# Backward pass of layer 0: squares, norms and transposes of the next block moved to the front of a block, and each state step put in front of the next scan

## The chip, the cores and the metric

The kernel runs as one program on the 8 cores of one Trainium2 chip. Each core works alone on half of one of four sequences (a core of a pair has the sequence reversed); nothing is exchanged between them during the run. The time is device microseconds of the slowest core. A core has five engines with queues of their own: TensorE (PE), VectorE (DVE), ScalarE (ACT), GpSimd (POOL) and SyncE (SP, which here only issues DMAs). They meet through semaphores: an instruction waits until counts that others raise are reached, and everything behind it on its own engine waits with it.

## The reference

Two layers over 8192 latent and 256 context tokens of width 1024. Layer 0 is a gated linear attention in both directions, layer 1 a gated recurrence. The part that matters here, for each direction of layer 0:

```python
h = modulate(rms_norm(x, norm_pre[i]), sh, scl)
q, k, v, g, lr_f, lr_b = jnp.split(h @ w_in, splits, axis=-1)
log_a = jax.nn.log_sigmoid(lr @ w + bias) / GLA_GATE_NORM
# per chunk:
cum = jnp.cumsum(gc, axis=2)
o_inter = (qc * jnp.exp(cum)) @ state
state = state * jnp.exp(last) + (kc * jnp.exp(last - cum)).T @ vc
```

## The kernel before, in words

Layer 0 has two stages. The first, which the change touches, runs backward over the sequence in 17 blocks (`NBLK`): block 0 holds the context (2 tiles of 128 tokens), each other one 4 tiles (512 tokens). For each block it makes values, keys, queries and decays, stores them for the second stage, and carries the backward state `SF` from chunk to chunk. The second stage and layer 1 follow, each a block of code with an end of its own; the change leaves them alone but for one wait in layer 1.

For a tile of block i the steps are: load of x into `XT` (4 buffers, line 348); `square` on ScalarE (the sum of squares, line 564); `rstd` on GpSimd, for two tiles at once (lines 409 and 411); `norm` on VectorE, into `XN` (2 buffers, so a norm waits until the transpose two tiles back has landed, line 631); `trans` on SP, a DMA transpose of `XN` into `HT`, followed by the load of the tile four further on (lines 355, 348). For a block: `mod` on VectorE (8 instructions over `HT`, line 643, when all its transposes have landed); `mlr`, TensorE's small product for the gates (line 496); `lr` (VectorE, line 672); four value products (line 472), each copied by ScalarE to `VV` (`vals`, 525); four gate products (463), each followed by exponential and logarithm on ScalarE (`exps`, 534 and 536), the cumulative sum on VectorE (`scan`, 620), and two more exponentials on ScalarE (`dec1`, `dec2`, lines 544 to 552); four key or query groups on TensorE (`keyq`, 484) and their products with the decays on VectorE (`mult`, 659, in four pairs).

The states of block i - 1 run inside block i, at most four: TensorE's product `kv` (448, which waits for the state before it), VectorE's `state` (601, four instructions, which wait for the GpSimd product before it), GpSimd's `state16` (419, the state times its decay, as bf16 in `SBT`), and SP's store of it (`put_state`, 360). TensorE takes a state between its value products.

All orders are written out by hand, one list per engine. SP works in this order in each block: four transposes of the keys of block i - 1 (`kk`, 376), the stores `qk_s` (2 MB), `v_s` (1 MB) and `h_s` (1 MB, the block's own `HT` after `mod`), and then state stores and the transposes of block i + 1. The blocks are a loop: `mod` of block i + 1 stands in block i between the `mult` pairs, so that TensorE can begin block i + 1 with `mlr`.

Of the kernel before, what the change touches and what calls it, by code (L numbers as in the profile page):

```python
# [16 lines left out]
NBLK = NB + 1  # L17
# [46 lines left out]
def _build(counts):  # L64
# [275 lines left out]
    with nc.Block() as block:  # L340
        @block.sync
        def _(sp):
# [24 lines left out]
            for i in range(NBLK + 1):  # L367
                ms = kvs(i - 1)
# [20 lines left out]
                if i == 0:  # L389
                    sp.wait_ge(*sb_ok.at("zero"))  # L390
                    sp.dma_start(out=sb_s[1], in_=SBT[1].rearrange("p a b -> p (a b)")).then_inc(*sb_st.tick("zero"))
                for k in range(4):
                    if k < len(ms):
                        put_state(ms[k])
                    if i + 1 < NBLK and k in (0, 2):
                        trans(i + 1, k)
                        trans(i + 1, k + 1)
            for s in (qk_st, v_st, h_st, sb_st):
                for w in s.ends():
                    sp.wait_ge(*w)  # L400
# [2 lines left out]
        def _(pool):  # L403
# [19 lines left out]
            rstd(0, 0)  # L423
            for i in range(NBLK + 1):
                ms = kvs(i - 1)
                if len(ms) > 0:
                    state16(ms[0])
                if i + 1 < NBLK:
                    rstd(i + 1, 0)
                for m in ms[1:3]:  # L430
                    state16(m)
                if i + 1 < NBLK:
                    rstd(i + 1, 1)
                for m in ms[3:]:
                    state16(m)

        @block.tensor
# [77 lines left out]
        def _(act):  # L515
# [51 lines left out]
            square(0, 0)  # L567
            square(0, 1)
            for i in range(NBLK):
                vals(i, 0)  # L570
                exps(i, 0)
                vals(i, 1)
                exps(i, 1)
                dec1(i, 0)
                vals(i, 2)
                dec2(i, 0)
                exps(i, 2)
                dec1(i, 1)
                square(i + 1, 0)
                dec2(i, 1)  # L580
                square(i + 1, 1)
                vals(i, 3)
                exps(i, 3)
                square(i + 1, 2)
                dec1(i, 2)
                square(i + 1, 3)
                dec2(i, 2)
                dec1(i, 3)
                dec2(i, 3)

        @block.vector
        def _(dve):
# [73 lines left out]
            for i in range(NBLK):  # L666
                ms = kvs(i - 1)
                dve.wait_ge(*ps[4].at(("lr", i)))
                if i:
                    dve.wait_ge(*ps[4].at(("gate", i - 1, 3)))  # L670
                    dve.wait_ge(*ps[5].at(("gate", i - 1, 3)))
                dve.tensor_scalar(LR[:, 0:nti(i) * 128], bank(4)[:, 0:nti(i) * 128], GROW[:, 2:3], None, ALU.add
                                  ).then_inc(*lr_ok.tick(i))
                scan(i, 0)
                scan(i, 1)
                for m in ms[0:1]:
                    state(m)
                scan(i, 2)
                for m in ms[1:2]:
                    state(m)  # L680
                norm(i + 1, 0)
                norm(i + 1, 1)
                scan(i, 3)
                for m in ms[2:3]:
                    state(m)
                mult(i, 0, 0)
                norm(i + 1, 2)
                norm(i + 1, 3)
                mult(i, 0, 1)
                for m in ms[3:4]:  # L690
                    state(m)
                mod(i + 1)
                mult(i, 1, 0)
                mult(i, 1, 1)
# [727 lines left out]
    with ExitStack() as st:  # L1422
# [56 lines left out]
        with nc.Block() as block:  # L1479
# [184 lines left out]
            def _(dve):  # L1664
# [9 lines left out]
                for s in range(NS):  # L1674
# [20 lines left out]
                    if 0 <= u < NV:  # L1695
# [5 lines left out]
                        dve.scalar_tensor_tensor(TI[:, pr, 0:N], TI[:, pr, 0:N], 1.0, Q[:, pr, 0:N], ALU.add, ALU.mult  # L1701
                                                 ).then_inc(*t_ok.tick(("n", u, "t")))
                        dve.wait_ge(*t_ok.at(("n", u, "t")))
                        for e in range(2):
                            co = 2 * up + e
                            dve.scalar_tensor_tensor(TI[:, co, 0:N], tp(ZC, u, 2 * RZ)[:, e, 0:N], LVT[:, 0, co:co + 1],  # L1706
# [115 lines left out]
```

## Time and profile before

| | us |
|---|---|
| median of 3 runs | 3214.97 (3204.93 to 3386.08) |
| profiled execution | 3201.81 |
| span of its slowest core (core 3) | 3200.1 |
| spans of cores 0 to 7 | 3168.0, 3164.9, 3186.2, 3200.1, 3180.3, 3151.5, 3185.1, 3198.1 |
| mean granted TensorE clock of core 3, as a share of 2.4 GHz | 0.892 |
| busy over the whole span, core 3 | PE 74%, DVE 68%, ACT 55%, POOL 35% |

The busy shares are means over stages with different limits. The stage of the change begins at 172 us and ends about 975 us after the start; its blocks can be told apart in the trace by the one `lr` instruction in each.

### The profile page before, as it was taken

Reading aid. Unit: us, or ns where it says so; the run is one execution under the profiler, and the core shown is the slowest. Engines: PE = TensorE matmul, PEld = TensorE weight load, DVE = VectorE, ACT = ScalarE, POOL = GpSimd, SP = SyncE. Lnnn points to the kernel's source line nnn. Section 1 sums busy time; section 2 is a strip of 40 time slices with the busy share of each in tenths; the row PEclk is TensorE's granted clock in tenths of the full one; section 3 lists DMA queues with packets and bytes.
Section 4 is the critical chain, followed back from the end, with each engine's and each line's share of the span. In section 5 each row is a group of like instructions: output and inputs, shape, how many; then the busy total and the mean of one; then the engine's idle time right before and its main releaser. Section 6 shows DMA issues by size and latency. Waiting matters only on the chain. (4 is left out here: it accounts for less than half of the span.)

```text
span 3200.1 us, 42967 instructions; the slowest of 8 cores (3151.5 to 3200.1 us)
## 1 busy us (share of the span) xinstructions
PE 2380.4 (74%) x11064; PEld 1060.0 (33%) x11064; DVE 2165.5 (68%) x2795; ACT 1768.8 (55%) x2960; POOL 1127.1 (35%) x1140
## 2 busy tenths in 40 slices
PE   4757877787776868999995867779999961465655
PEld 0123333333333434555553323234444420122222
DVE  0136667767674547667674688777778784799996
ACT  0034654565443535666662666667667673977771
POOL 2001211221122435555553334332322232255656
PEclk8879999999988889999997989899999985677777
DMA  9745766666649999999994100011444436556764
GB/s 244 213 132 160 202 194 182 203 203 195 187 136 255 208 220 285 282 278 291 284 257 110 42 21 20 14 30 58 149 166 152 152 142 160 178 188 228 224 200 161
DMA packets 477318, 560.40 MB, mean 175 GB/s; under 512 B 301068, under 2 KB 311564, under 8 KB 477076
## 3 DMA queue, kind: packets, MB, share of 16 engines
q1 hardware_dynamic: 463000, 535.90, 58.2%
q0 software_dynamic: 14080, 21.76, 4.1%
q8 instruction: 96, 1.57, 0.2%
q14 instruction: 142, 1.16, 0.1%
HBM read 303.77 MB, written 202.26 MB: 158 GB/s over the span
## 5 line engine op out<-in xcount | busy, mean ns | idle before, releaser
L905 PE MATMUL ps<-wout,ogt 128*128 128x512 bf16 x1056 | 266.0, 398 | 81.1 <-DVE ty L1016 42.4
L419 POOL TENSOR_TENSOR sbt<-sf,elb 128x1024 bf16<-128x1024 f32 x65 | 123.8, 1905 | 555.9 <-DVE sf L601 481.9
L1199 PE MATMUL ps<-hl,win 128*128 128x512 bf16 (+1 forms) x1360 | 317.5, 379 | 1.6 <-DVE hl L1339 1.6
L1590 PE MATMUL ps<-wo,hg 128*128 128x512 bf16 x640 | 184.1, 448 | 138.6 <-DVE hg L1692 81.7
L1161 POOL CAST zc<-zc 128x1024 bf16<-128x1024 f32 (+1 forms) x85 | 98.6, 1160 | 524.8 <-DVE zc L1378 493.7
L484 PE MATMUL ps<-ht,wq 128*128 128x512 bf16 (+1 forms) x1088 | 240.7, 378 | 49.8 <-DVE qk L659 49.8
L1231 PE MATMUL ps<-zh,diag 128*128 128x512 bf16 (+1 forms) x680 | 181.4, 416 | 126.3 <-POOL zh L1167 113.5
L525 ACT CAST vv<-ps 128x1024 bf16<-128x1024 f32 x66 | 66.6, 1010 | 363.4 <-PE ps L472 363.4
L472 PE MATMUL ps<-wq,ht 128*128 128x512 bf16 x1056 | 263.2, 406 | 1.0 <-DVE qk L659 1.0
L620 DVE TENSOR_TENSOR_SCAN cb<-cm,eb 128x1024 f32<-128x1024 bf16 (+1 forms) x72 | 160.7, 2236 | 152.3 <-ACT eb L536 152.3
L867 PE MATMUL ps<-wgp,lh 128*128 128x512 bf16 x1056 | 242.9, 384 | 18.5 <-DMA lh<-h_s 18.5
L1289 ACT CAST zh<-ps 128x512 bf16<-128x512 f32 (+1 forms) x170 | 97.2, 571 | 258.8 <-PE ps L1199 247.1
L1412 DVE TENSOR_TENSOR_SCAN hb<-ra,hc,ti 128x512 f32<-128x512 f32 (+1 forms) x170 | 217.6, 1321 | 0.0
L982 ACT ACTIVATE s16f<-sf,elf 128x256 bf16<-128x256 f32 x260 | 110.9, 497 | 187.5 <-DVE sf L1028 187.0
L1016 DVE SCALAR_TENSOR_TENSOR ty<-ps,rsy,gpl 128x1024 f32<-128x1024 f32 x66 | 84.7, 1284 | 183.8 <-POOL rsy L837 183.8
L1213 PE MATMUL ps<-zc,wgb 128*128 128x512 bf16 (+1 forms) x680 | 176.2, 377 | 28.1 <-ACT ra L1302 22.5
L1199 PEld LDWEIGHTS ps<-hl,win 128*128 128x128 bf16 x1360 | 135.7, 100 | 159.3 <-issue 14.0
L1181 POOL TENSOR_TENSOR qq<-ra 128x1024 f32<-128x1024 f32 (+1 forms) x85 | 166.2, 1955 | 53.2 <-ACT ra L1318 51.6
L1396 DVE SCALAR_TENSOR_TENSOR ti<-ti,qq 128x1024 f32<-128x1024 f32 (+1 forms) x85 | 118.7, 1396 | 95.5 <-ACT qq L1330 95.5
L905 PEld LDWEIGHTS ps<-wout,ogt 128*128 128x128 bf16 x1056 | 102.5, 101 | 205.1 <-issue 117.4
L1559 POOL TENSOR_TENSOR hf<-hf,hbl 128x1024 f32<-128x1024 f32 x40 | 107.2, 2680 | 166.5 <-DVE hc L1718 161.0
L484 PEld LDWEIGHTS ps<-ht,wq 128*128 128x128 bf16 x1088 | 106.1, 100 | 175.1 <-issue 61.9
(153 smaller groups left out, 5470.3 us busy)
## 6 DMA issues: line engine op xcount, KB each, us to landing
lqk<-qk_s SPq DMA_DIRECT2D x66, 512.0 KB, 5.9
xt<-x SPq DMA_DIRECT2D x64, 512.0 KB, 5.2
qk_s<-qk SPq DMA_DIRECT2D x16, 2048.0 KB, 7.7
lx<-x SPq DMA_DIRECT2D x64, 512.0 KB, 7.1
aw<-ada_w SPq DMA_DIRECT2D x12, 2048.0 KB, 18.1
zc_s<-zc SPq DMA_DIRECT2D x40, 512.0 KB, 2.8
hb_s<-hb SPq DMA_DIRECT2D x40, 512.0 KB, 2.6
zcf<-zc_s SPq DMA_DIRECT2D x40, 512.0 KB, 5.4
```

The source lines that it names most:

```text
L419: pool.tensor_tensor(SBT[m % 2], SF, ELB[:, :, kid(m):kid(m) + 1].broadcast_to([128, 4, 256]), ALU.mult).then_inc(*sb_ok.tick(m))
L472: m = pe.matmul(bank(p + hf), HT[i % 2][:, tt, dc, :], WQ[:, dc, hf * 512:(hf + 1) * 512], start=dc == 0, stop=dc == 7)
L484: m = pe.matmul(bank(p + h2)[:, 0:nt * 128], WQ[:, dc, c0:c0 + 128], HT[i % 2][:, 0:nt, dc, :], start=dc == 0, stop=dc == 7)
L620: m = dve.tensor_tensor_scan(o, CM[:, s], l, 0.0, ALU.mult, ALU.add)
L867: m = pe.matmul(bank(hf), LH[j % RL][:, dc, :], WGP[:, dc, hf * 512:(hf + 1) * 512], start=dc == 0, stop=dc == 7)
L905: m = pe.matmul(bank(2 + hf), OGT[j % 2][:, vc, :], WOUT[:, vc, hf * 512:(hf + 1) * 512], start=vc == 0, stop=vc == 7)
L1181: pool.tensor_tensor(Q[:, 2 * (u % 5):2 * (u % 5) + 2, 0:N], a, a, ALU.mult).then_inc(*aa_ok.tick(u))
L1199: m = pe.matmul(bank(e)[:, 0:N], WIN[:, dc, ct * 128:(ct + 1) * 128], hview(i)[:, dc, :], start=dc == 0, stop=dc == 7)
L1213: m = pe.matmul(bank(b0 + g)[:, 0:N], WGB[g][:, dt, p, e * 128:(e + 1) * 128], tp(ZC16, u, 4)[:, dt, 0:N], start=dt == 0, stop=dt == 1)
L1231: m = pe.matmul(bank(2 + e)[:, 0:N], DIAG[:, ct, j, :], ZH[i % 2][:, ct, j + 1:j + 1 + N], start=j == 0, stop=j == 3)
L1412: dve.tensor_tensor_scan(tp(HB, u, 4)[:, e, 0:N][:, ::-1], A[:, co, 0:N][:, ::-1], TI[:, co, 0:N][:, ::-1], HC[:, 1, co:co + 1], ALU.mult, ...
L1590: m = pe.matmul(bank(b0 + hf), HG[i % 2][:, ct, tt * 128:(tt + 1) * 128], WO[:, ct, hf * 512:(hf + 1) * 512], start=ct == 0, stop=ct == NC ...
```

## The change

On SP, the transposes of tiles 0 and 1 of the next block come before the first state store, tiles 2 and 3 before the second. On GpSimd, `rstd` of the next block's first pair comes before the first `state16`, that of the second pair before the second. On ScalarE, squares 0 and 1 of the next block open a block, 2 and 3 follow the second exponentials. On VectorE, norms 0 and 1 open a block, norms 2 and 3 follow scan 2, and each state stands in front of the scan after it, the last one in front of `mod`. TensorE's order is the same. In layer 1, VectorE also waits for the load of `ZC` that it is about to read.

```diff
                 for k in range(4):
+                    if i + 1 < NBLK and k < 2:
+                        trans(i + 1, 2 * k)
+                        trans(i + 1, 2 * k + 1)
                     if k < len(ms):
                         put_state(ms[k])
-                    if i + 1 < NBLK and k in (0, 2):
-                        trans(i + 1, k)
-                        trans(i + 1, k + 1)
...
                 ms = kvs(i - 1)
+                if i + 1 < NBLK:
+                    rstd(i + 1, 0)
                 if len(ms) > 0:
                     state16(ms[0])
                 if i + 1 < NBLK:
-                    rstd(i + 1, 0)
-                for m in ms[1:3]:
-                    state16(m)
-                if i + 1 < NBLK:
                     rstd(i + 1, 1)
-                for m in ms[3:]:
+                for m in ms[1:]:
                     state16(m)
...
             for i in range(NBLK):
+                square(i + 1, 0)
+                square(i + 1, 1)
                 vals(i, 0)
                 exps(i, 0)
                 vals(i, 1)
                 exps(i, 1)
+                square(i + 1, 2)
+                square(i + 1, 3)
                 dec1(i, 0)
...
-                square(i + 1, 0)
                 dec2(i, 1)
-                square(i + 1, 1)
                 vals(i, 3)
                 exps(i, 3)
-                square(i + 1, 2)
                 dec1(i, 2)
-                square(i + 1, 3)
...
+                norm(i + 1, 0)
+                norm(i + 1, 1)
                 scan(i, 0)
-                scan(i, 1)
                 for m in ms[0:1]:
                     state(m)
-                scan(i, 2)
+                scan(i, 1)
                 for m in ms[1:2]:
                     state(m)
-                norm(i + 1, 0)
-                norm(i + 1, 1)
-                scan(i, 3)
+                scan(i, 2)
+                norm(i + 1, 2)
+                norm(i + 1, 3)
                 for m in ms[2:3]:
                     state(m)
+                scan(i, 3)
                 mult(i, 0, 0)
-                norm(i + 1, 2)
-                norm(i + 1, 3)
                 mult(i, 0, 1)
...
                         dve.wait_ge(*t_ok.at(("n", u, "t")))
+                        dve.wait_ge(*zl_in.at(("n", u)))
```

VectorE, an ordinary block, from its `lr` on, before the change (`cb` is written by a scan, `sf` by a state, `xn` by norms, `qk` by a `mult` pair, `ht` by `mod`):

```order
L672 TENSOR_SCALAR lr<-ps,grow 128x512
L620 SCALAR_TENSOR_TENSOR cb<-cm,eb 128x1024 x2
L601 SCALAR_TENSOR_TENSOR sf<-sf,elb,ps 128x256 x4
L620 SCALAR_TENSOR_TENSOR cb<-cm,eb 128x1024
L601 SCALAR_TENSOR_TENSOR sf<-sf,elb,ps 128x256 x4
L631 TENSOR_SCALAR xn<-xt,rs 128x1024 x2
L620 SCALAR_TENSOR_TENSOR cb<-cm,eb 128x1024
L601 SCALAR_TENSOR_TENSOR sf<-sf,elb,ps 128x256 x4
L659 TENSOR_TENSOR qk<-ps,eb 128x2x4x128 x2
L631 TENSOR_SCALAR xn<-xt,rs 128x1024 x2
L659 TENSOR_TENSOR qk<-ps,cb 128x2x4x128 x2
L601 SCALAR_TENSOR_TENSOR sf<-sf,elb,ps 128x256 x4
```

The same place after the change, from the first norms behind `lr` (line numbers are two lower there):

```order
L629 TENSOR_SCALAR xn<-xt,rs 128x1024 x2
L618 SCALAR_TENSOR_TENSOR cb<-cm,eb 128x1024
L599 SCALAR_TENSOR_TENSOR sf<-sf,elb,ps 128x256 x4
L618 SCALAR_TENSOR_TENSOR cb<-cm,eb 128x1024
L599 SCALAR_TENSOR_TENSOR sf<-sf,elb,ps 128x256 x4
L618 SCALAR_TENSOR_TENSOR cb<-cm,eb 128x1024
L629 TENSOR_SCALAR xn<-xt,rs 128x1024 x2
L599 SCALAR_TENSOR_TENSOR sf<-sf,elb,ps 128x256 x4
L618 SCALAR_TENSOR_TENSOR cb<-cm,eb 128x1024
L657 TENSOR_TENSOR qk<-ps,eb 128x2x4x128 x2
L657 TENSOR_TENSOR qk<-ps,cb 128x2x4x128 x2
L599 SCALAR_TENSOR_TENSOR sf<-sf,elb,ps 128x256 x4
```

The first norm pair has moved from behind the second state to right behind `lr`, the second from between the `mult` pairs to behind scan 2, and a state now stands ahead of each of the scans 1, 2 and 3. In both, `mod` and the last two `mult` pairs follow.

SP, the same block, from the store of `h_s` on, before:

```order
L387 DMA h_s<-ht 128x4x1024
L360 DMA sb_s<-sbt 128x1024
L355 DMA_TRANSPOSE ht<-xn 128x8x128
L348 DMA xt<-x 128x1024
L355 DMA_TRANSPOSE ht<-xn 128x8x128
L348 DMA xt<-x 128x1024
L360 DMA sb_s<-sbt 128x1024 x2
L355 DMA_TRANSPOSE ht<-xn 128x8x128
```

And after:

```order
L387 DMA h_s<-ht 128x4x1024
L355 DMA_TRANSPOSE ht<-xn 128x8x128
L348 DMA xt<-x 128x1024
L355 DMA_TRANSPOSE ht<-xn 128x8x128
L348 DMA xt<-x 128x1024
L360 DMA sb_s<-sbt 128x1024
L355 DMA_TRANSPOSE ht<-xn 128x8x128
```

The first two transposes and the loads of x behind them no longer stand behind the first state store (`sb_s`) but directly behind the large stores; the second two stand behind one state store, not three.

## Rows read from the trace of the kernel before

**Rows 1.** One line of code, L672: count, durations, first and last start; cores 3, 7.

```profile
L672 DVE TENSOR_SCALAR lr<-ps,grow x17: 486/742/750, 188.0 to 915.8; 128x512 bf16<-128x512 f32 x16, 128x256 bf16<-128x256 f32 x1
...
L672 DVE TENSOR_SCALAR lr<-ps,grow x17: 484/743/752, 194.6 to 913.6; 128x512 bf16<-128x512 f32 x16, 128x256 bf16<-128x256 f32 x1
```

**Rows 2.** Timeline, VectorE, core 3: start, duration, instruction; the second block's `lr`.

```profile
226.56 0.75 DVE L672 TENSOR_SCALAR lr<-ps,grow 128x512 bf16<-128x512 f32 x1 [1.67 <-PE ps L496]
```

**Rows 3.** Timeline, VectorE, quiet block; in brackets idle time before, and its releaser.

```profile
504.97 0.74 DVE L672 TENSOR_SCALAR lr<-ps,grow 128x512 bf16<-128x512 f32 x1
510.01 2.29 DVE L620 TENSOR_TENSOR_SCAN cb<-cm,eb 128x1024 f32<-128x1024 bf16 x1 [4.30 <-ACT eb L536]
...
519.04 2.89 DVE L620 TENSOR_TENSOR_SCAN cb<-cm,eb 128x1024 f32<-128x1024 bf16 x1 [1.42 <-ACT eb L536]
...
527.20 2.28 DVE L620 TENSOR_TENSOR_SCAN cb<-cm,eb 128x1024 f32<-128x1024 bf16 x1
529.40 1.62 DVE L601 SCALAR_TENSOR_TENSOR sf<-sf,elb,ps 128x256 f32<-128x256 f32 x4
530.95 2.34 DVE L659 TENSOR_TENSOR qk<-ps,eb 128x1024 bf16<-128x1024 f32 x2
534.49 1.42 DVE L631 TENSOR_SCALAR xn<-xt,rs 128x1024 bf16<-128x1024 f32 x2 [1.20 <-POOL rs L411]
...
542.49 2.67 DVE L643 TENSOR_SCALAR ht<-ht,gv,modt 128x512 bf16<-128x512 bf16 x8 [2.76 <-DMA ht<-xn]
545.08 2.35 DVE L659 TENSOR_TENSOR qk<-ps,eb 128x1024 bf16<-128x1024 f32 x2
...
549.61 0.74 DVE L672 TENSOR_SCALAR lr<-ps,grow 128x512 bf16<-128x512 f32 x1
```

**Rows 4.** Timeline, ScalarE, same block: third logarithm; a square and its read.

```profile
517.81 1.06 ACT L536 ACTIVATE eb<-eb 128x1024 f32<-128x1024 f32 x1
...
519.83 1.04 ACT L564 ACTIVATE jk<-xt 128x1024 bf16<-128x1024 f32 x1
520.78 0.18 ACT L564 ACTIVATION_READ_ACCUMULATOR jk<-xt 128x1 f32 x1
```

**Rows 5.** Timeline, GpSimd, same block: the first state product.

```profile
517.88 1.90 POOL L419 TENSOR_TENSOR sbt<-sf,elb 128x1024 bf16<-128x1024 f32 x1 [20.43 <-DVE sf L601]
```

**Rows 6.** Timeline, TensorE, same block: `mlr`.

```profile
545.42 1.89 PE L496 MATMUL ps<-ht,wq 128*128 128x512 bf16 x8 [3.49 <-DVE ht L643]
```

**Rows 7.** Timeline, SP's queue, same block: start and duration of the issue.

```profile
511.46 1.09 SPq L387 DMA_DIRECT2D h_s<-ht  x1
519.86 0.33 SPq L360 DMA_DIRECT2D sb_s<-sbt  x1
...
526.80 1.22 SPq L355 DMA_TRANSPOSE ht<-xn  x1
...
528.72 1.22 SPq L355 DMA_TRANSPOSE ht<-xn  x1
```

**Rows 8.** DMA issues of narrow windows, in that order; last column us to landing.

```profile
h_s<-ht SPq DMA_DIRECT2D x1, 1024.0 KB, 13.5
...
sb_s<-sbt SPq DMA_DIRECT2D x1, 256.0 KB, 5.7
...
ht<-xn SPq DMA_TRANSPOSE x1, 3.1
...
ht<-xn SPq DMA_TRANSPOSE x1, 4.7
```

**Rows 9.** Timeline, the last transition, core 3: `mod` and GpSimd's product.

```profile
907.08 4.26 DVE L643 TENSOR_SCALAR ht<-ht,gv,modt 128x512 bf16<-128x512 bf16 x8
...
907.21 2.04 POOL L419 TENSOR_TENSOR sbt<-sf,elb 128x1024 bf16<-128x1024 f32 x1 [5.68 <-DVE sf L601]
```

**Rows 10.** Windows: length, busy us of PE, PEld, DVE, ACT, POOL, granted clock, DMA share, GB/s.

```profile
359.30:362.70 3.40, 1.86 (x5) 0.73 (x6) 3.40 (x6) 0.00 (x0) 0.00 (x0) 0.50 0.00 0
362.70:366.10 3.40, 3.40 (x10) 1.18 (x8) 3.07 (x4) 0.00 (x0) 0.00 (x0) 0.50 0.00 0
```

## The prediction

> **What bounds the kernel now.** The change lies in one stage, the backward pass of layer 0, so I read the engines there in order of time, not the page's shares. The tile `lr` is written once per block, so its seventeen instructions mark the blocks: on core 3, the slowest, they start from 188.0 to 915.8, on core 7 from 194.6 to 913.6 [rows 1]. The first block (two tiles) takes 226.56 - 188.0 = 38.5 us [rows 1, 2]; the other fifteen average (915.8 - 226.56) / 15 = 45.95 us on core 3 and, if its first block is as long, (913.6 - 194.6 - 38.5) / 15 = 45.4 us on core 7.
>
> In a quiet block, 504.97 to 549.61, the period is 44.64 us [rows 3]. From here times in a block count from its `lr` at 504.97. The reader should look at what ends each VectorE wait. Scans wait for ScalarE. The norms wait for GpSimd, since `rstd` stands behind state products in its queue (1.20 us before the norm pair at 534.49). The change of `ht` waits 2.76 us for the last transpose (`DMA ht<-xn`) [rows 3]. TensorE then waits 3.49 us for `ht` [rows 6]. So the loop is: late norms, late transposes, `mod`, the last `mult` pair, `lr`. No engine is full.
>
> Two other things matter. The DMAs of SP land in the order of issue: `h_s`, issued at 511.46, lands 13.5 us later, at 20.0 in the block, because `qk_s` and `v_s` (3 MB) are ahead of it; `sb_s`, only 256 KB, issued at 519.86, needs 5.7 us and lands 0.6 us behind `h_s` [rows 7, 8]. And GpSimd's state product holds VectorE up: the scan at 519.04 took 2.89 instead of 2.28 us, beside a product that ran from 517.88 to 519.78 [rows 3, 5].
>
> **The change, part by part.** No instruction is added in layer 0, all are moved.
>
> *Norms 0 and 1 to the block's start.* Their squares now run on ScalarE while it waits for the first value product, and `rstd` is ready before `lr`. VectorE is idle there: its first scan could only start at 510.01, 4.3 us after `lr`. 1.4 us goes into that gap: cost 0. If the gap were gone, 1.4 us per block.
>
> *Squares 2 and 3 ahead of `dec1(0)`.* They cost ScalarE 2 x (1.04 + 0.18 for the read of the sum) = 2.4 us in front of the third logarithm, which ended at 518.87 [rows 4]: scan 2 is ready at 14.07 + 2.4 = 16.5 instead of 14.07. With state 1 before it and GpSimd's product of 1.90 us beside it, I have it end at 19.2. This is hidden as long as something later holds the block, which is the next item.
>
> *Transposes 0 and 1 directly behind `h_s`.* SP issued `h_s` until 512.55, so it issues them at about 7.6 and, 1.9 us later as there, 9.5 rather than at 21.8 and 23.7 [rows 7]. They do not land early: they queue behind 4 MB of stores, until 20.0. The trace has no transpose in that place. In the quiet block transpose 0 lands at 526.80 + 3.1 = 529.9 and transpose 1, with one load of x between, at 528.72 + 4.7 = 533.4, 3.5 us apart [rows 7, 8]. For transpose 0 behind `h_s` I take 1.1 us, between `sb_s`'s 0.6 and half of 3.5. So they land at 21.1 and 24.6. Bounds: 14.2 if they passed the stores (9.5 + 4.7), 27.0 if transpose 0 also took 3.5. I take 24.6, since `sb_s` shows the order kept.
>
> *Norms 2 and 3 behind scan 2.* Each reuses the `xn` buffer of a transpose two back: norm 2 waits until 21.1, norm 3 until 24.6, and **everything behind them on VectorE waits too**. This new wait, 1.9 + 2.7 us, is what is late next. Behind it stands, from start-to-start distances [rows 3]: norm 3 0.7; state 2 1.55; scan 3 2.2; first two `mult` pairs 4.53 (as from 545.08 to 549.61); state 3 1.55; `mod` 2.59; last two pairs 4.53. Sum 17.65.
>
> *State 3 now stands directly in front of `mod`.* Before, `mod` waited for the DMA while GpSimd's product ran. Now they start together. The trace has that once per core, in the last transition, where no x load delays the transposes: `mod` at 907.08 took 4.26 us beside a product that started at 907.21 (2.04 us) [rows 9], 4.26 - 2.67 = 1.59 us more. So the chain is 19.24 us, and the period 24.6 + 0.1 + 19.24 = **43.9 us**. The Trainium skill ("SBUF — State Buffer", Who interferes with whom) says that a VectorE operation in a two-port mode, or with two SBUF inputs, and a GpSimd operation that reads SBUF exclude each other for the whole instruction, whoever starts first. By that rule `mod` pays up to 1.9 us, 0.3 us more per block, or 4 us in all; the row decides for 1.59.
>
> *TensorE's clock.* TensorE idles longer. Its fourth gate product waits for ScalarE until some 2.4 us later than before, at about 16, and two key/query groups (8 matmuls take 1.89 us [rows 6], 16 some 3.7) behind it end near 23.7. The third waits for the first `mult` pair, 24.7 + 0.7 + 1.55 + 2.2 + 2.27 = 31.4. Before, its longest pause was the 3.49 us. In the trace the granted clock was 0.50 (1.2 GHz) from 359.30 to 366.10 around a pause: TensorE was busy for only 1.86 of the first 3.40 us, so back at work at 360.84, and had half speed for another 5.3 us [rows 10]. The last two groups, 7.4 us from 31.5 on, then end at 38.9 plus half of what is spent at half speed, at most 3.4 if that lasts 6.8 us; the last `mult` pair needs them at 41.6. So 0 to 0.7 us; I take 0.2. In return the blocks stretched by a low clock (45.95 against 44.64 on average) lose most of that stretch, as the value products no longer set the pace. Period 44.1.
>
> *The wait for `zl_in` in layer 1.* The tile is loaded seven steps ahead, and TensorE has waited three steps earlier for `z16`, the load issued just before it: 0; if not hidden, 45 waits.
>
> *Sum.* Thirteen ordinary blocks: core 3 13 x (45.95 - 44.1) = 24 us, core 7 13 x (45.4 - 44.1) = 17 us. The three others are estimates. First block: no stores ahead and transposes early: 7 us (bounds 3 and 10). Second: its stores are those of two tiles, so the transposes land near 19.7, and the path over ScalarE holds at about 39.7: 4.5. Last transition: no x load between the transposes, and `mod`'s 1.59 was already in before: 3.5. Core 3 gains 39, core 7 about 32 (3 for its last transition), and core 7 becomes the slowest: 3198.1 - 32 = 3166 us of span. The profiled execution took 3201.8 us with a span of 3200.1, so 3168. It lies 0.4% below the median of 3214.97; in the terms of such medians I say **3170 us**.
>
> **Rivals.**
> 1. *The queue does not hold.* Transposes land by 19, norms 2 and 3 do not wait. Then scan 3 runs at about 21.8, when ScalarE has the last logarithm (16.3 for the third, and a round of five instructions of some 1.05 us [rows 4] behind it), and the period is near 39.2 (21.8 + 2.2 + 4.53 + 1.55 + 4.18 + 4.53, and a bit): on core 7 13 x 6.2 = 81 and 14.5 more, **3105 us**. Against it: `sb_s` and `h_s` [rows 8].
> 2. *`mod` escapes the collision* (GpSimd's product waits for VectorE instead): period 42.5, 21 us less, **3150 us**. Against: rows 9.
> 3. *The lock hits scan 3 too.* State 2 is now directly before scan 3. At 907.08 and 907.21 VectorE's next instruction began 0.13 us ahead of the product [rows 9], so the scan, one long instruction, should be first and make the product wait, which costs nothing, as state 3 comes 4.5 us behind the scan. If the product wins, 1.9 us per block: period 46.0, 3170 + 25 = **3195 us**.
> 4. *Slower: transposes queue in full.* If each takes its 4.7 us one after the other, they land at 24.7 and 29.4 and the period is 48.8: on core 7 13 x 3.4 = 44 us lost, 14.5 gained, **3230 us**. It decides from a landing of 27.0 on (13 x 1.1 = 14.5 lost), just the upper bound above. Against: 3.5 us between the two with a load between.
> 5. *No change*: gains in one wait given back in the next on all blocks, **3208 us**, between profiled execution and median; for it speaks that the new waits (4.6 us) are as long as the removed ones (2.76 + 1.20).
>
> **How the numbers follow.** Forecast 0.55 (its own range 3150 to 3190); rival 1 0.12; rival 2 0.10; rival 3 0.10; rival 4 0.06; rival 5 0.07. Leaving out a part of rivals 1 and 4 gives 3115 to 3215. A measurement of this kernel tells about 2% (64 us) from no change, so below 3151 counts as faster: rival 1, half of rival 2 and a bit of the forecast, 0.20. Slower than 3279: 0.02, and 0.01 for the unforeseen. Within 2%: 0.77.
>
> **What would show it.** Right: `lr` starts every 43 to 45 us; norm 3 (the second of the pair behind scan 2) waits for `DMA ht<-xn` until about 24.6; `mod` takes about 4.26 us with no DMA wait; the products beside scan 1 and 3 start late, not the scans; granted clock 0.50 in a slice of most blocks near 30 to 36. Wrong: a period under 41 (the queue) or over 46 (lock at scan 3, or landings past 27). The forecast fails first at the landing of transpose 1: each us of it is a us per block, 13 us in all.

## The result, and the profile after

| | before | after |
|---|---|---|
| median in the comparison, us | 3209.95 (3200.5 to 3386.08) | 3162.74 (3150.86 to 3167.0) |
| ratio, 95% interval | | 0.9844 [0.9817, 0.9871] |
| profiled execution, us | 3201.81 | 3167.0 |
| span of the slowest core, us | 3200.1 (core 3) | 3165.2 (core 6) |
| first to last `lr`, mean of 8 cores (lowest to highest) | 718.9 (705.5 to 727.8) | 672.9 (670.4 to 676.5) |
| last `lr` to the end of the span, mean of 8 cores | 2268.6 (2253.3 to 2284.5) | 2273.5 (2254.2 to 2297.4) |

The kernel is 1.6% faster, about 47 us between the medians, where 45 had been forecast (3214.97 to 3170). In some executions the cores of one die or of both show a lower granted clock and the whole takes some per cent longer; the ratios leave these out, the medians and ranges hold them, and without the one among the four before (3386.08) the median before is 3204.93, 42 us above the kernel after. The last two rows are worked out for each core from the first and last start of `lr` and from its span. The changed stage is 46.0 us shorter. They also show that the slowest core's span says this badly: core 6 gained 721.7 - 671.8 = 49.9 us in the stage, but its rest was 2297.4 us, 13 us longer than any core's rest before.

The change in the stage stands clear of its spread: three other profiles of the same stage code, which the experiments with the `zl_in` wait below give, have 724.0, 723.0 and 720.2 us.

One line of code, L670 (`lr`), on cores 3, 6 and 7 after; it answers to [rows 1]:

```profile
L670 DVE TENSOR_SCALAR lr<-ps,grow x17: 484/744/752, 193.8 to 866.2; 128x512 bf16<-128x512 f32 x16, 128x256 bf16<-128x256 f32 x1
...
L670 DVE TENSOR_SCALAR lr<-ps,grow x17: 484/735/751, 196.0 to 867.8; 128x512 bf16<-128x512 f32 x16, 128x256 bf16<-128x256 f32 x1
...
L670 DVE TENSOR_SCALAR lr<-ps,grow x17: 484/734/751, 191.8 to 864.2; 128x512 bf16<-128x512 f32 x16, 128x256 bf16<-128x256 f32 x1
```

On core 6 the sixteen distances between `lr` starts are 29.3 us (block 0), 40.1, then 42.3 to 44.1 (mean 43.15), and 41.4 for the last. On the same core before they were 38.2, 43.9, then 44.9 to 46.9 (mean 45.76), and 44.7.

The timeline of VectorE, core 6, one ordinary block (start, duration, instruction; in brackets the idle time before it and its releaser); it answers to [rows 3]:

```profile
525.05 0.74 DVE L670 TENSOR_SCALAR lr<-ps,grow 128x512 bf16<-128x512 f32 x1
525.71 1.40 DVE L629 TENSOR_SCALAR xn<-xt,rs 128x1024 bf16<-128x1024 f32 x2
531.24 2.29 DVE L618 TENSOR_TENSOR_SCAN cb<-cm,eb 128x1024 f32<-128x1024 bf16 x1 [4.13 <-ACT eb L534]
...
535.01 2.29 DVE L618 TENSOR_TENSOR_SCAN cb<-cm,eb 128x1024 f32<-128x1024 bf16 x1
539.17 1.66 DVE L599 SCALAR_TENSOR_TENSOR sf<-sf,elb,ps 128x256 f32<-128x256 f32 x4 [1.87 <-POOL sbt L419]
542.25 2.89 DVE L618 TENSOR_TENSOR_SCAN cb<-cm,eb 128x1024 f32<-128x1024 bf16 x1 [1.43 <-ACT eb L534]
546.47 0.75 DVE L629 TENSOR_SCALAR xn<-xt,rs 128x1024 bf16<-128x1024 f32 x1 [1.33 <-DMA ht<-xn]
549.24 0.75 DVE L629 TENSOR_SCALAR xn<-xt,rs 128x1024 bf16<-128x1024 f32 x1 [2.01 <-DMA ht<-xn]
549.90 1.65 DVE L599 SCALAR_TENSOR_TENSOR sf<-sf,elb,ps 128x256 f32<-128x256 f32 x4
551.47 2.28 DVE L618 TENSOR_TENSOR_SCAN cb<-cm,eb 128x1024 f32<-128x1024 bf16 x1
...
559.75 4.25 DVE L641 TENSOR_SCALAR ht<-ht,gv,modt 128x512 bf16<-128x512 bf16 x8
...
568.45 0.73 DVE L670 TENSOR_SCALAR lr<-ps,grow 128x512 bf16<-128x512 f32 x1
```

Read it from the two `xn` rows. Norm 2 starts 21.42 us and norm 3 24.19 us into the block, both released by the landing of a transpose. Behind norm 3 VectorE never pauses: 568.45 - 549.24 = 19.21 us to the next `lr`. So the block is 24.19 + 19.21 = 43.4 us. Everything ahead of the two norms has slack.

The view of waits of VectorE in the stage, before on core 7 and after on core 6 (total us, times, longest):

```profile
DVE cb L620 <- ACT eb L536: 133.4, 49, 6.8
DVE ht L643 <- DMA ht<-xn: 42.9, 15, 4.0
DVE xn L631 <- POOL rs L411: 33.9, 30, 3.3
```

```profile
DVE cb L618 <- ACT eb L534: 98.9, 38, 5.2
DVE xn L629 <- DMA ht<-xn: 43.3, 23, 3.2
DVE sf L599 <- POOL sbt L419: 20.5, 11, 1.9
...
DVE ht L641 <- DMA ht<-xn: 1.9, 1, 1.9
```

The 42.9 us that `mod` waited for the DMA have gone to norms 2 and 3 (43.3 us); over the eight cores it is 38.5 to 46.1 us before and 40.9 to 50.6 after. What is really gone is the wait for `rs` (33.9 us) and a part of that for ScalarE. New are a state's wait for GpSimd and a longer `mod`: 4.26 us on average in the 104 ordinary blocks of the eight cores (13 on each), where it was 2.68.

GpSimd, core 6, same block, where [rows 5 and 9] had 1.90 and 2.04 us:

```profile
535.34 3.65 POOL L419 TENSOR_TENSOR sbt<-sf,elb 128x1024 bf16<-128x1024 f32 x1 [15.43 <-DVE sf L599]
...
551.82 3.63 POOL L419 TENSOR_TENSOR sbt<-sf,elb 128x1024 bf16<-128x1024 f32 x1 [8.82 <-DVE sf L599]
560.09 2.14 POOL L419 TENSOR_TENSOR sbt<-sf,elb 128x1024 bf16<-128x1024 f32 x1 [4.64 <-DVE sf L599]
```

The products that start 0.3 us behind scan 1 (535.01) and scan 3 (551.47) are recorded 1.7 us longer, while the scans keep 2.29 and 2.28 us. The one beside `mod` takes 2.14 us and `mod` 4.25: there it is VectorE that pays, and it pays in one of the eight instructions. They start 0.32 us apart and take 0.40 or 0.41 us each, but for the third, the first to start after the product (560.09):

```profile
560.39 1.99 DVE L641 TENSOR_SCALAR ht<-ht,gv,modt 128x512 bf16<-128x512 bf16 x1
```

In all 104 ordinary blocks just one of the eight is held like this, the third in 97 and the fourth in 7.

SP's queue, core 6, same block (start and duration of the issue); it answers to [rows 7]:

```profile
532.48 1.08 SPq L387 DMA_DIRECT2D h_s<-ht  x1
533.75 8.51 SPq L355 DMA_TRANSPOSE ht<-xn  x1
...
543.73 1.64 SPq L355 DMA_TRANSPOSE ht<-xn  x1
```

And the DMA issue of `h_s` in that block (KB, us to landing), as in [rows 8]:

```profile
h_s<-ht SPq DMA_DIRECT2D x1, 1024.0 KB, 13.3
```

`h_s` lands at 532.48 + 13.3 = 545.8, 20.7 us into the block, and norm 2, which waits for transpose 0, starts 0.7 us later. The issue of transpose 0 alone holds SP for 8.51 us, against 1.22 in [rows 7] (6.15 to 9.40 us over the 104 ordinary blocks, against 1.22 to 1.25 before), so transpose 1 is issued at 18.7 in the block.

TensorE, core 6, the four key/query groups in two pairs, the last pair behind `mult`, and the granted clock around them (windows: length, busy us of PE, PEld, DVE, ACT, POOL, clock, DMA share, GB/s):

```profile
541.89 7.07 PE L482 MATMUL ps<-ht,wq 128*128 128x512 bf16 x32
...
556.15 8.69 PE L482 MATMUL ps<-ht,wq 128*128 128x512 bf16 x32 [3.60 <-DVE qk L657]
564.67 1.89 PE L494 MATMUL ps<-ht,wq 128*128 128x512 bf16 x8
```

```profile
554.00:558.00 4.00, 1.85 (x5) 0.74 (x6) 4.00 (x4) 3.82 (x6) 1.45 (x1) 0.50 0.88 297
```

The first two groups take 7.07 us, the last two 8.69, where the first part runs at 0.50 of the clock (1.2 GHz) behind a pause of 3.60 us. Here it costs the block nothing: VectorE goes from `mod` through the last two `mult` pairs to `lr` without a pause, and `mlr`, which ends at 566.56, is done before `lr` at 568.45.

### The profile page after: what moved, and what is told of

The parts are those of the page before. It is cut to its first block and busy times, and to the rows that moved or that the text cites. A ratio compares the mean times of both kernels' runs of the same rounds, so it can differ in the third digit from the quotient of the medians.

```text
span 3165.2 us, 43012 instructions; the slowest of 8 cores (3122.9 to 3165.2 us)
## 1 busy us (share of the span) xinstructions
PE 2398.3 (76%) x11064; PEld 1066.7 (34%) x11064; DVE 2166.3 (68%) x2795; ACT 1774.9 (56%) x2960; POOL 1179.5 (37%) x1140
## 5 line engine op out<-in xcount | busy, mean ns | idle before, releaser
L419 POOL TENSOR_TENSOR sbt<-sf,elb 128x1024 bf16<-128x1024 f32 x65 | 173.4, 2667 | 476.9 <-DVE sf L599 400.3
L482 PE MATMUL ps<-ht,wq 128*128 128x512 bf16 (+1 forms) x1088 | 274.7, 418 | 47.5 <-DVE qk L657 47.5
L470 PE MATMUL ps<-wq,ht 128*128 128x512 bf16 x1056 | 251.9, 394 | 0.3 <-DVE qk L657 0.2
L1197 PEld LDWEIGHTS ps<-hl,win 128*128 128x128 bf16 x1360 | 135.5, 100 | 158.9 <-issue 13.3
L1179 POOL TENSOR_TENSOR qq<-ra 128x1024 f32<-128x1024 f32 (+1 forms) x85 | 166.4, 1958 | 52.8 <-ACT ra L1316 51.3
L482 PEld LDWEIGHTS ps<-ht,wq 128*128 128x128 bf16 x1088 | 114.8, 107 | 199.1 <-issue 125.2
```

What stands on the lines that cost most here:

```text
L419: pool.tensor_tensor(SBT[m % 2], SF, ELB[:, :, kid(m):kid(m) + 1].broadcast_to([128, 4, 256]), ALU.mult).then_inc(*sb_ok.tick(m))
L470: m = pe.matmul(bank(p + hf), HT[i % 2][:, tt, dc, :], WQ[:, dc, hf * 512:(hf + 1) * 512], start=dc == 0, stop=dc == 7)
L482: m = pe.matmul(bank(p + h2)[:, 0:nt * 128], WQ[:, dc, c0:c0 + 128], HT[i % 2][:, 0:nt, dc, :], start=dc == 0, stop=dc == 7)
L1179: pool.tensor_tensor(Q[:, 2 * (u % 5):2 * (u % 5) + 2, 0:N], a, a, ALU.mult).then_inc(*aa_ok.tick(u))
L1197: m = pe.matmul(bank(e)[:, 0:N], WIN[:, dc, ct * 128:(ct + 1) * 128], hview(i)[:, dc, :], start=dc == 0, stop=dc == 7)
```

## Experiments

Two theories stand against each other. **A**: the block hangs on the landing of transposes 0 and 1 behind the 4 MB of stores, and on the 19.2 us of VectorE work queued behind norm 3. **B**: it hangs on other things (the chain of states and scans, the length of VectorE's list), and the DMA wait only fills slack. The first four kernels share their runs of the kernel before (median 3217.58), the next four too (3209.19), and the last three (lowest 3194.23). Every stage length comes from one profiled execution. The stage's length is the mean over 8 cores from the first to the last `lr`, as above: 718.9 before, 672.9 after.

**Norms 2 and 3 two places later.** The kernel after, with this edit:

```diff
                 scan(i, 2)
-                norm(i + 1, 2)
-                norm(i + 1, 3)
                 for m in ms[2:3]:
                     state(m)
                 scan(i, 3)
+                norm(i + 1, 2)
+                norm(i + 1, 3)
                 mult(i, 0, 0)
```

> The changed kernel with one edit: norms 2 and 3 of the next block stand behind scan 3 instead of behind scan 2. Theory A (the changed block is held by norms 2 and 3, which wait for transpose 1 behind the stores, landing 24 us into the block, with state 2 and scan 3 queued behind them): state 2 and scan 3 now run before the wait, scan 3 from about 22, the norms again until 24 to 25.5; mult pairs, state 3, and mod when transpose 3 has landed, near 32. Period 39 to 40 instead of 43.2, some 50 us less than the changed kernel: 3105 to 3120. Rival B (the landing is not what holds the block, the chain over ScalarE or TensorE's clock does): period stays 43 to 44, 3155 to 3170. Rival C (it goes over to the last transposes, which are now issued later): mod waits for DMA by 3 us or more and the period is 42 to 43.

Ratio to before 0.9753 [0.9708, 0.9799], median 3141.4 us; stage 643.2 us, 29.7 less than after. On core 0 the ordinary blocks average 40.68 us. VectorE, core 0, one block of this kernel:

```profile
494.39 1.62 DVE L599 SCALAR_TENSOR_TENSOR sf<-sf,elb,ps 128x256 f32<-128x256 f32 x4
496.75 2.29 DVE L618 TENSOR_TENSOR_SCAN cb<-cm,eb 128x1024 f32<-128x1024 bf16 x1 [0.74 <-ACT eb L534]
498.96 1.39 DVE L629 TENSOR_SCALAR xn<-xt,rs 128x1024 bf16<-128x1024 f32 x2
...
506.36 2.67 DVE L641 TENSOR_SCALAR ht<-ht,gv,modt 128x512 bf16<-128x512 bf16 x8
509.48 2.36 DVE L657 TENSOR_TENSOR qk<-ps,eb 128x1024 bf16<-128x1024 f32 x2 [0.46 <-PE ps L482]
512.93 2.36 DVE L657 TENSOR_TENSOR qk<-ps,cb 128x1024 bf16<-128x1024 f32 x2 [1.10 <-PE ps L482]
```

The state and the scan that had stood behind the waiting norms are done while the transposes are still under way, and the norms no longer wait. That is A. The new limits come in view at once: scan 3 waits 0.74 us for ScalarE, and the last `mult` pairs for TensorE, 13.0 us in the stage (18 times; after, on the same core: 2.7 us, twice). So the period is a little above the 39 to 40 us expected, and the time, 3141.4 us, above the 3105 to 3120.

The edit did a second thing that was not intended. In 91 of the 104 ordinary blocks `mod` takes 2.67 us and not 4.26, because GpSimd's product starts only behind it. SP now issues transposes 2 and 3, which wait for the norms, later, and the store of state 1 stands behind them, so the buffer that the product writes comes free later:

```profile
509.88 1.90 POOL L419 TENSOR_TENSOR sbt<-sf,elb 128x1024 bf16<-128x1024 f32 x1 [7.66 <-DMA sb_s<-sbt]
```

Over all blocks `mod` is 1.38 us shorter on average, of the 2.7 us by which the ordinary block shrank. How much of the 29.7 us is the norms' wait and how much this collision, the run alone does not say; taken by itself below, the collision is worth 12.9 us of the stage.

**The stores behind transposes 0 and 1.** The kernel after, with SP's order changed (the three stores keep their waits and sizes):

```diff
-                    sp.dma_start(out=qk_s[c0:c0 + nt].rearrange("c p a b -> p c (a b)"),
...
-                    sp.dma_start(out=v_s[c0:c0 + nt].rearrange("c p n -> p c n"), in_=VV[(i - 1) % 2][:, 0:nt]
...
-                    sp.dma_start(out=h_s[c0:c0 + nt].rearrange("c p n -> p c n"),
...
                         trans(i + 1, 2 * k)
                         trans(i + 1, 2 * k + 1)
+                    if k == 0:
...
+                            sp.dma_start(out=qk_s[c0:c0 + nt].rearrange("c p a b -> p c (a b)"),
...
+                            sp.dma_start(out=v_s[c0:c0 + nt].rearrange("c p n -> p c n"), in_=VV[(i - 1) % 2][:, 0:nt]
...
+                            sp.dma_start(out=h_s[c0:c0 + nt].rearrange("c p n -> p c n"),
...
```

> The changed kernel with one edit on SP: the stores of qk, v and h (4 MB) are issued behind transposes 0 and 1 and their x loads, not ahead of them. Theory A (the queue lands in order of issue): transposes 0 and 1 land by 10 to 13 us into the block, norms 2 and 3 do not wait any more, but transposes 2 and 3 now stand behind the 4 MB and land near 33. Period about 40, 40 to 45 us less than the changed kernel: 3115 to 3130. Rival B (transposes land late for another reason, such as their own rate): norm 3 still waits until 20 or later, period 43, no change. Rival C (the stores hold up transposes 2 and 3 more than that): mod waits for DMA, period 43 or more.

Ratio 0.9703 [0.9644, 0.9762], from two executions (3112.06 and 3126.11 us; the median of all six is 3221.8). The stage is 636.7 us, but this one profile is hard to compare: on cores 0, 1, 4 and 5 the granted clock from 190 to 800 us was 0.80 or 0.81, on the others 0.93 to 0.96 (kernel after: 0.87 to 0.90), and the cores lie between 618.0 and 654.2 us. SP and VectorE, core 0, one block:

```profile
515.97 1.23 SPq L355 DMA_TRANSPOSE ht<-xn  x1
...
517.92 1.23 SPq L355 DMA_TRANSPOSE ht<-xn  x1
```

```profile
528.49 2.48 DVE L622 TENSOR_TENSOR_SCAN cb<-cm,eb 128x1024 f32<-128x1024 bf16 x1 [1.83 <-ACT eb L538]
530.90 1.39 DVE L633 TENSOR_SCALAR xn<-xt,rs 128x1024 bf16<-128x1024 f32 x2
```

With no stores ahead the transpose's issue is 1.23 us again, not 8.51, and the norms stand where they stood in the kernel after but do not wait. So the wait and the held issue both come from the 4 MB ahead of them. Here the collision of `mod` is no large part of the gain: 76 of the 104 ordinary blocks still have it (`mod` 3.87 us on average against 4.26), and the time is about the 3115 to 3130 us that A expected.

**Only the states' order**, on the kernel before, and **only the norms, squares and transposes**, on the kernel after. Two kernels, each with one half of the change:

```diff
                 scan(i, 0)
-                scan(i, 1)
                 for m in ms[0:1]:
                     state(m)
-                scan(i, 2)
+                scan(i, 1)
                 for m in ms[1:2]:
                     state(m)
+                scan(i, 2)
                 norm(i + 1, 0)
                 norm(i + 1, 1)
-                scan(i, 3)
                 for m in ms[2:3]:
                     state(m)
+                scan(i, 3)
```

> The kernel before with only the order of states and scans on VectorE changed (each state in front of the next scan, norms 0 and 1 between scan 2 and state 2, norms 2 and 3 where they were). Theory A (the gain of the change comes from the early norms and transposes): period within 0.5 us of before, mod still waits 2 to 3 us for the last transpose; 3195 to 3215. Rival B (it comes from the states, which release TensorE's and GpSimd's state products earlier): most of the 47 us gain, 3160 to 3175.

> The changed kernel with the old order of states and scans on VectorE (scan 0, scan 1, state 0, scan 2, state 1, norms 2 and 3, scan 3, state 2), squares, rstd, norms and transposes as changed. Theory A: the same as the changed kernel, period 43 to 44, 3155 to 3175: the same instructions stand behind the landing of transpose 1 and mod still meets GpSimd's product. Rival B (the states matter): at least 20 us slower than the changed kernel, 3185 or more.

The states alone: 0.9958 [0.9902, 1.0014], 3216.92 us, stage 712.8. The norms alone (the reverse edit of scans and states): 0.9833 [0.9783, 0.9883], 3167.53 us, stage 672.3, which is the whole change's 672.9. Waits of VectorE in the stage, core 0, states only:

```profile
DVE cb L620 <- ACT eb L536: 85.8, 20, 6.5
DVE xn L631 <- POOL rs L411: 52.8, 30, 3.3
DVE ht L643 <- DMA ht<-xn: 46.8, 15, 4.8
DVE sf L601 <- POOL sbt L419: 26.2, 14, 1.9
```

Earlier states bring GpSimd's products forward too, in front of `rstd`: less waiting for ScalarE, more for `rs` (52.8 against 33.9 us on core 0 before), about the same for the last transpose (46.8 against 44.8). The stage of this kernel is 6 to 11 us below the four profiles of the stage before (718.9 to 724.0), so the states may bring that much alone. On top of the early norms they bring nothing (672.3 without them, 672.9 with them). All of the change's gain in the stage is there with the early squares, norms and transposes alone.

**State 3 between the first two `mult` pairs**, so that GpSimd's product is over before `mod`; the store of state 1 goes ahead of transposes 2 and 3. The kernel after, with:

```diff
-                    if k < len(ms):
-                        put_state(ms[k])
+                    for m in ((ms[0:2], [], ms[2:3], ms[3:4])[k] if i + 1 < NBLK else ms[k:k + 1]):
+                        put_state(m)
...
                 mult(i, 0, 0)
-                mult(i, 0, 1)
                 for m in ms[3:4]:
                     state(m)
+                mult(i, 0, 1)
                 mod(i + 1)
```

> The changed kernel with state 3 on VectorE between the first two mult pairs instead of directly in front of mod, and SP's store of state 1 ahead of transposes 2 and 3 (so that GpSimd's last product does not wait for it). Theory A (mod pays for GpSimd's product beside it): mod takes 2.67 instead of 4.25 us, period 41.5 to 42 instead of 43.2, 20 to 25 us less than the changed kernel: 3135 to 3150. Rival B (it only moves the loss: mod now waits for transposes 2 and 3, or the product lengthens another instruction): period 43, no change.

Ratio 0.9829 [0.9766, 0.9892], median 3152.24 us, stage 660.0. VectorE, core 5:

```profile
509.60 2.66 DVE L641 TENSOR_SCALAR ht<-ht,gv,modt 128x512 bf16<-128x512 bf16 x8
512.49 2.36 DVE L657 TENSOR_TENSOR qk<-ps,eb 128x1024 bf16<-128x1024 f32 x2 [0.23 <-PE ps L482]
515.95 2.35 DVE L657 TENSOR_TENSOR qk<-ps,cb 128x1024 bf16<-128x1024 f32 x2 [1.10 <-PE ps L482]
```

`mod` takes 2.66 us instead of 4.25 (so in all 104 ordinary blocks), as the product now ends just ahead of it; those 1.59 us are the collision. In this block most of it (0.23 + 1.10) is given back as a wait for TensorE, which over the stage is 10.4 to 15.2 us on the eight cores, against 1.6 to 3.0 after. 12.9 us are left, about 0.9 per block, where 20 to 25 had been expected. The ratios of the two kernels (0.9829 and 0.9844) can't tell it.

**Both together.** Transposes 0 and 1, then `v_s` and `h_s`, then transposes 2 and 3, then `qk_s` (first kernel), and the early state 3 with it (second kernel):

```diff
                         trans(i + 1, 2 * k)
                         trans(i + 1, 2 * k + 1)
+                    if k == 0:
...
+                            sp.dma_start(out=v_s[c0:c0 + nt].rearrange("c p n -> p c n"), in_=VV[(i - 1) % 2][:, 0:nt]
...
+                            sp.dma_start(out=h_s[c0:c0 + nt].rearrange("c p n -> p c n"),
...
+                    if k == 1 and i:
...
+                        sp.dma_start(out=qk_s[c0:c0 + nt].rearrange("c p a b -> p c (a b)"),
...
```

> As the run with the stores behind transposes 0 and 1, but the store of qk (2 MB) further back, behind transposes 2 and 3 and their x loads. All orders of the other engines as in the changed kernel. Theory A (only the order in SP's queue decides when transposes land): transposes 2 and 3 land near 28 instead of 33, mod waits for no DMA, period 38 to 39.5, 20 us less than that run and some 60 us less than the changed kernel: 3095 to 3110. Rival B (another limit is reached at 40: TensorE, whose last groups then stand directly in front of the last mult pairs, with its clock low): period 40 to 41, 3110 to 3125.

> The previous run with, in addition, state 3 between the first two mult pairs and the store of state 1 ahead of transposes 2 and 3. Theory A: mod meets no product in any block, period 38 to 38.5, up to 15 us less than the previous run. Rival B (TensorE holds the last mult pairs by then): the same as the previous run within 5 us.

The first has no ratio; two of its five executions took 3087.82 and 3095.48 us, close to the 3095 to 3110 expected, and three took 3211 to 3267. In the profile (3095.48) its spans are 3067.2 to 3093.7 us and the stage is 612.1. In this kernel too GpSimd's product waits for a store and misses `mod`, which takes 2.66 us in all 104 ordinary blocks, so its 60.8 us below the kernel after hold the collision as well. The second: **0.9602 [0.9562, 0.9642]**, median 3083.9 us, stage 606.7. Its 5.4 us below the first can't be the collision, which was gone already. VectorE, core 5:

```profile
507.03 1.66 DVE L606 SCALAR_TENSOR_TENSOR sf<-sf,elb,ps 128x256 f32<-128x256 f32 x4 [1.86 <-POOL sbt L426]
...
512.92 1.39 DVE L636 TENSOR_SCALAR xn<-xt,rs 128x1024 bf16<-128x1024 f32 x2
...
523.00 1.65 DVE L606 SCALAR_TENSOR_TENSOR sf<-sf,elb,ps 128x256 f32<-128x256 f32 x4 [2.68 <-POOL sbt L426]
...
526.84 2.69 DVE L648 TENSOR_SCALAR ht<-ht,gv,modt 128x512 bf16<-128x512 bf16 x8
```

But for one wait per core (1.5 to 2.4 us, `mod`) no wait for a transpose is left, and the period is 38.1 to 38.7 us on the eight cores. It is 79 us below the kernel after (3162.74 to 3083.9, each against runs of the kernel before whose medians agree within 1 us). What holds it now is mixed: ScalarE ahead of the scans, GpSimd's product ahead of a state (2.68 us here).

**The wait for `zl_in` alone**, on the kernel before, twice, and once with the wait at every fifth pair only:

```diff
                         dve.wait_ge(*t_ok.at(("n", u, "t")))
+                        dve.wait_ge(*zl_in.at(("n", u)))
```

```diff
+                        if up == 0:
+                            dve.wait_ge(*zl_in.at(("n", u + 4)))
```

> The kernel before with nothing but the added wait for the load of ZC in layer 1. Theory A: it never waits, the same time as before within 5 us, ratio 1.00. Rival B: part of the measured gain or loss lies there, 5 us or more.

> The kernel before with only the wait for zl_in in the last stage, once more and with more rounds, since the first such run gave 1.0041 [1.0013, 1.0069], 13 us, of which its trace showed only some 2 us in the stage that holds the wait (409.2 to 410.4 against 406.6 to 409.3 us). Theory A (each of the 45 waits costs the 0.08 us by which the pause ahead of the next instruction grew, and nothing else): 45 x 0.08 = 3.6 us, ratio 1.001. Theory B (the 13 us are real and lie somewhere the trace did not show): ratio 1.003 to 1.005 again. Theory C (it costs nothing, what I wrote ahead of the change's run): 1.000, with 1 in the interval.

> The kernel before with the wait for zl_in only at every fifth pair, for the load that the fifth pair from there needs (9 waits, not 45, and the same data). Theory A: 9 x 0.08 = 0.7 us, ratio 1.000, 3 us below the run with all 45; the pause of 0.17 us in front of the next instruction then stands 9 times, not 45 times. Theory B: 1.001 to 1.004, as the waits that it still has stand in front of later loads. Theory C: 1.000 and the same as the run with 45.

Ratios: 1.0041 [1.0013, 1.0069], then 1.0008 [0.9972, 1.0044], and 1.0000 [0.9962, 1.0039] for the sparse wait. The first, 13 us, did not come back, though the interval of the second does not exclude it. What came back is small and in one place. Idle time ahead of the instruction behind the wait (last two numbers: us idle in all, and ended by the instruction before it), first in the kernel before, then in the repeat, then with the sparse wait:

```profile
L1706 DVE SCALAR_TENSOR_TENSOR tif<-zcf,lvt,tif 128x512 f32<-128x512 f32 (+1 forms) x90 | 107.6, 1236 | 5.4 <-DVE tif L1701 0.5
```

```profile
L1707 DVE SCALAR_TENSOR_TENSOR tif<-zcf,lvt,tif 128x512 f32<-128x512 f32 (+1 forms) x90 | 115.6, 1325 | 8.5 <-DVE tif L1701 8.5
```

```profile
L1708 DVE SCALAR_TENSOR_TENSOR tif<-zcf,lvt,tif 128x512 f32<-128x512 f32 (+1 forms) x90 | 100.2, 1154 | 5.7 <-DVE tif L1701 1.6
```

The load was never late with the 45 waits, but each of them adds (8.5 - 5.4) / 45 = 0.07 us of idle time, the same on all eight cores, 3.1 us together. The last stage, from the first to the last `hg` (mean of 8 cores), is 407.6 us before, 409.8 and 409.7 with the 45 waits, 407.7 with 9, and 409.6 in the kernel after. So the wait costs 2 us of the stage.

**The fastest version with the sparse wait:**

> The fastest version so far (qk_s behind transposes 2 and 3, v_s and h_s behind transposes 0 and 1, state 3 between the first two mult pairs; 3083.9 us and 0.9602 [0.9562, 0.9642] of the kernel before) with the wait for zl_in at every fifth pair only. Theory A: 3 us less than it, about 3081 us, ratio 0.959; block period 38.1 to 38.5 us as there. Theory B: 3075 to 3083 us. Theory C: 3084 us, the same.

Ratio 0.9649 [0.9585, 0.9712], median 3115.2 us of six runs, the lowest 3094.22, where 3075 to 3084 had been expected; stage 613.7. On cores 4 and 5 the granted clock from 190 to 800 us was 0.82 (0.95 to 0.97 on the six others) and the ordinary blocks take 40.1 us; the six others have a stage of 607.9 on average, near the 606.7 of the version with all waits. The 2 us can't be told at this spread, and the intervals of the two overlap.

## Why the prediction was right, and where it missed

**Right: the loop.** It was named as landing of transpose 1, then an unbroken VectorE chain of 19.24 us with `mod` at 4.26. Measured: 19.21 us, `mod` 4.25. That norms 2 and 3 would wait in place of `mod`, with all of VectorE behind them, is what the profile shows (43.3 us of waiting against 42.9). Moving the norms took the wait away (0.9753), and so did moving the stores (0.9703).

**Right: the stores keep the transposes back.** `h_s` lands at 20.7 in the block (20.0 predicted), transpose 0 some 0.6 us later (1.1), transpose 1 at about 24.1 (24.6). Over the 104 ordinary blocks transpose 1 lands at 22.8 to 25.1, on average at 23.85. The Trainium skill ("DMA: Bandwidth & Descriptors", Queues, rings and completion order) says that each DMA engine takes descriptors of its ring in order; this trace agrees, with transpose 0 landing 0.6 us behind the store issued before it and 12.6 us after its own issue. Rival 1 (the queue does not hold) and rival 4 (27.0 and later) both fall with that landing.

**Right: who pays at the collisions.** Scan 3 keeps 2.28 us in all 104 ordinary blocks and the product behind it is stretched (to between 2.3 and 3.6 us); beside `mod` VectorE pays 1.59 us. Rivals 2 and 3 fall. The order of the starts decides: in 18 of the blocks the product starts 0.18 to 0.46 us ahead of scan 1, keeps its 1.90 us, and the scan takes 3.58 to 3.87; in the other 86 the scan starts first and keeps 2.29. The rule of the Trainium skill weighed there ("SBUF — State Buffer", Who interferes with whom), an exclusion in which the first comer keeps the ports, fits the scans' 2.28 beside 3.65 us; `mod` is eight instructions, not one, so the product comes in between two of them (2.14 us) and the next one takes 1.99 us.

**Missed: transpose 1's issue time.** I had it issued at 9.5. It was issued at 18.7, because SP was held 8.51 us in the issue before it. The landing came out nearly the same, so in this step only the result was right, not the path. Whether transpose 1 would land earlier if it were issued at 9.5, no run shows.

**Missed: scan 2.** Predicted to end at 19.2, it ended at 20.1 (17.20 + 2.89): state 1 waited 1.87 us for the product that scan 1 had stretched, a consequence of the collision that the prediction called free. It is hidden by the DMA wait, which was therefore 1.33 + 2.01 us in that block, not 1.9 + 2.7.

**Missed in size: the period.** 44.1 was predicted, 43.06 to 43.27 measured on the eight cores. About 0.75 is the landing of transpose 1 (23.85 on average against 24.6). 0.2 was for TensorE's clock, which is hidden: the last groups did run at 0.50 of the clock for some 4 us (8.69 against 7.07 us), but the `mult` pairs waited for them only twice in the stage, 2.1 us. The term of the sum that was mis-sized is the thirteen ordinary blocks. They average 46.09 us before and 43.06 after on core 3, 45.65 and 43.11 on core 7: 39 and 33 us, where 24 and 17 had been forecast. 13 x 1.0 of the miss is the period after, the rest the one before, which I had averaged over fifteen blocks, the shorter second and last among them. The three others came out as estimated: the first block gained 6.5 to 8.9 us on cores 0, 3, 6 and 7 (7 predicted), the second 3.8 to 4.8 (4.5), the last 4.6 on core 3, 2.2 on core 7 and 3.3 on core 6 (3.5 and 3).

**Missed: the `zl_in` wait**, predicted at 0 because the load is early. It is early, and the 45 waits still cost 2 us of their stage.

**So the total is nearer than its steps, and that is luck.** The sum gave 3168 us for the profiled execution, 34 below the 3201.8 before. In terms of the median, which by the prediction's own words is 0.4% higher, that is 3181 and not 3170, so 11 of the 45 us came out of no step. The profiled executions lie 34.8 us apart, close to those 34, but by two misses that cancel. The stages of cores 3 and 7 shrank by 55.4 and 46.6 us, where 39 and 32 had been predicted. The profiled time came out at 3167 and not some 13 us lower, as the slowest core was then one whose rest, the same code but for that wait, took 2297.4 us; before, no core's rest passed 2284.5. Over the kernels before, after and tried (the one with all three stores late aside), the mean of the rest over the 8 cores runs from 2264.8 to 2280.9 us, though its code is the same but for that wait. Why it varies wasn't tried, and stays open.

**Right: the states' order brings nothing in the changed block.** It was no term of the sum, but follows from it: everything ahead of norm 2 has slack, and with the old order the stage is 672.3 against 672.9 us. On the kernel before, the states alone gave 0.9958 [0.9902, 1.0014] and a stage 6 to 11 us shorter, so there the order may bring a little.

## What to carry to other kernels

A wait moved to an earlier place in an in-order queue takes everything behind it along: the same two norms in front of one state and one scan made the stage 30 us longer than behind them, a part of it by a collision that moved along. Ask of each moved instruction not only when its inputs are there, but when its output buffer is free, and by which queue that is decided. Then look at the bulk stores in that queue: putting 4 MB of stores behind two small transposes took the ratio from 0.9844 to 0.9703, nearly as much again as the whole change. And look at what else an edit moves: two of these kernels lost a collision between VectorE and GpSimd, by a store that landed later.

## What the runs showed of the hardware

- The issue of a DMA transpose behind 4 MB of queued stores held SP for 8.51 us (6.15 to 9.40 us in 104 blocks); with no stores ahead it took 1.23 us. An issue queue can stall too, and everything behind it.
- A semaphore wait that is long satisfied still added 0.07 us of idle time on VectorE between two dependent instructions; 45 of them cost 2 us of the stage, and 9 instead of 45 gave it back.
- A GpSimd product is recorded with 3.65 instead of 1.90 us behind a VectorE scan that started 0.3 us before it. Where the product started 0.2 us first, it kept 1.90 us and the scan took 3.86 instead of 2.29. Next to eight short VectorE instructions it took 2.14 us, and one of the eight took 1.99 instead of 0.40.
